# Last state-space outputs split around the last scan, and the turned norm a block later

**Trace summary.** The page is one execution under the profiler, slowest core; times in us unless marked ns, Lnnn a source line. Parts: engine busy times, 40 slices in busy tenths (PEclk is TensorE's granted clock), DMA queues, the critical chain, the costliest instruction groups (busy, mean ns, idle before and its releaser), DMA issues.

```text
span 978.7 us, 18330 instructions; the slowest of 8 cores (969.1 to 978.7 us)
## 1 busy us (share of the span) xinstructions
PE 809.9 (83%) x5894; PEld 445.7 (46%) x5894; DVE 725.8 (74%) x1230; ACT 545.8 (56%) x967; POOL 191.5 (20%) x224
## 2 busy tenths in 40 slices
PE   1789997455644467888889999999999999999996
PEld 1244553344433333444445555555555554444442
DVE  5676888999999246888858999999999994233333
ACT  5475574864762246887857666666666663111111
POOL 1022010000000031000003544454445442000000
PEclk9899999578777678999999999999999999999998
DMA  9975484306357848644421444324444412233334
GB/s 261 325 219 171 119 244 80 73 12 135 70 110 163 196 116 139 184 131 136 145 88 22 55 66 66 40 40 63 65 66 55 66 22 55 86 109 107 122 94 129
DMA packets 77261, 108.76 MB, mean 111 GB/s; under 512 B 14464, under 2 KB 54448, under 8 KB 77168
## 3 DMA queue, kind: packets, MB, share of 16 engines
q1 hardware_dynamic: 44944, 73.05, 27.8%
q0 software_dynamic: 31936, 34.49, 18.7%
q10 hardware_dynamic: 288, 0.06, 0.0%
HBM read 96.85 MB, written 29.66 MB: 129 GB/s over the span
## 4 chain that ended last, share of the span: by engine, by line
PE 41%; DVE 35%; issue 10%; ACT 7%; DMA 4%; SPq 1%; DVEq 1%; POOL 0%; ACTq 0%; POOLq 0%
DVE cv L774 23%; PE wide L749 16%; PE wide L730 6%; PE wide L420 3%; DMA xt<-x 3%; PE wide L576 2%; DVE mm L768 2%; ACT PT L1235 2%; PE wide L434 2%; DVE mm L1052 2%; DVE PT L768 2%; PE wide L639 2%; PE wide L652 2%; PE wide L683 2%; PE psb L364 1%
## 5 line engine op out<-in xcount | busy, mean ns | idle before, releaser
L730 PE MATMUL wide<-h2T,wub 128*128 128x412 bf16 (+1 forms) x1760 | 308.7, 337 | 0.5 <-DVE cv L774 0.5
L774 DVE SCALAR_TENSOR_TENSOR cv<-wide,cw,cv 128x410 f32<-128x410 f32 (+1 forms) x440 | 277.5, 643 | 30.1 <-ACT cv L1235 4.0
L730 PEld LDWEIGHTS wide<-h2T,wub 128*128 128x128 bf16 x1760 | 170.6, 97 | 137.5 <-issue 0.9
L1235 ACT ACTIVATE cv<-wide,cb,cw 128x410 f32<-128x410 f32 (+1 forms) x220 | 151.6, 693 | 98.8 <-PE wide L730 98.6
L749 PE MATMUL wide<-wdn,actT 128*128 128x512 bf16 x704 | 152.1, 379 | 1.8 <-DVE cv L774 1.8
L1640 POOL TENSOR_TENSOR actT<-cv,cv 128x410 bf16<-128x410 f32 (+1 forms) x110 | 116.1, 1055 | 167.5 <-ACT cv L1235 125.7
L749 PEld LDWEIGHTS wide<-wdn,actT 128*128 128x128 bf16 x704 | 68.8, 98 | 85.0 <-issue 2.2
L768 DVE TENSOR_TENSOR x<-wide,x1r 128x512 f32<-128x512 f32 x32 | 21.9, 691 | 97.1 <-DMA x1r<-x_scr 77.1
L1235 ACT ACTIVATE stat<-stat,epsc 128x1 f32<-128x1 f32 x16 | 4.7, 295 | 108.3 <-DVE stat L768 108.3
L1235 ACT ACTIVATE cv<-cv 128x410 f32<-128x410 f32 (+1 forms) x110 | 58.7, 535 | 4.2 <-DVE cv L774 4.2
L420 PE MATMUL wide<-hT,w_in_bf 128*128 128x512 bf16 x224 | 52.4, 379 | 2.9 <-DVE hT L940 2.2
(11 more groups left out here) (185 smaller groups left out, 1196.3 us busy)
## 6 DMA issues: line engine op xcount, KB each, us to landing
xt<-x SPq DMA_DIRECT2D x32, 512.0 KB, 9.1
wub<-w_up POOLq DMA_DIRECT2D x22, 512.0 KB, 9.0
xc<-x SPq DMA_DIRECT2D x17, 512.0 KB, 4.3
x_scr<-x1t POOLq DMA_DIRECT2D x17, 512.0 KB, 5.0
x1r<-x_scr SPq DMA_DIRECT2D x16, 512.0 KB, 4.6
y<-yo SPq DMA_DIRECT2D x32, 256.0 KB, 2.1
wdn<-w_down POOLq DMA_DIRECT2D x22, 256.0 KB, 3.7
wst<-w_in SPq DMA_DIRECT2D x8, 640.0 KB, 16.7
```

The source lines that it names most:

```text
L730: ins = pe.matmul(pf[:, 0:n + 2], wub[(p // 2) % 2 * 2 + gv][:, k, p % 2 * 128:p % 2 * 128 + 128], h2T[:, k, 1 + t0:3 + t0 + n], start=(k ...
L774: v.scalar_tensor_tensor(out=out, in0=a, scalar=s, in1=b, op0=op0, op1=op1).then_inc(dve_done, dve_up(*key))
L1235: a.activation(out=out, in_=in_, func=func, **how).then_inc(act_done, act_up(*key))
```

**Starting point.**

| What | Value |
|---|---|
| Times of three runs | 978.86, 1074.91, 1083.95 us |
| Profiled execution: its own time, and its span | 980.2 us, 978.7 us (slowest core; the cores 969.1 to 978.7) |
| PE (TensorE) busy | 809.9 us, 83% |
| DVE (VectorE) busy | 725.8 us, 74% |
| ACT (ScalarE) busy | 545.8 us, 56% |
| POOL (GpSimd) busy | 191.5 us, 20% |
| PE busy from 313 to 325 us, granted clock | 0.83 us, 0.50 |
| PE busy from 401 to 495 us, granted clock | 79.52 us, 1.00 |
| ScalarE's copy `h2T<-psb` in the attention loop | 17 of them, 1009 ns each |
| Store `y_scr<-Yg`, issue to landing | 3.0 us (median, 303 to 350 us) |

**Computes.**

```python
def s5_bidirectional(u, ...):
    y = d_skip * ug
    for direction, rev in ((0, False), (1, True)):
        bu = einsum('blgc,gpc->blgp', ug, b_bar[direction])
        _, states = lax.associative_scan(_scan_op, (a, bu), reverse=rev, axis=1)
        y = y + real(einsum('gcp,blgp->blgc', cmat[direction], states))
    return y

def reference(...):
    h = rms_norm(x, norm_mix_g); proj = h @ w_in           # q, k, v, u
    attn = window_attention(partial_rope(q), partial_rope(k), v, sink)
    ys = gelu(s5_bidirectional(u, ...))
    ys = ys * sigmoid(ys @ w_glu)
    x = x + concat([rms_norm(attn, g), rms_norm(ys, g)]) @ w_out
    h = rms_norm(x, norm_ffn_g)
    up = depthwise_conv(h @ w_up, conv_w, conv_b)          # width 3
    x = x + (silu(gate) * val) @ w_down
    return rms_norm(x, norm_final_g)
```

**Patch.** For the last chunk the outputs are done in another order (`last_outputs`), and the last scan in halves of two pairs each; the memory areas of `ysgb` and `wst_ssm` change places with others, so that the cast can start when the scan is done. Three of the four tiles of y are cast before the fourth has landed. In the attention loop the turned norm of block n is made one block later, ahead of the mixed projection on TensorE and behind the norm's square on ScalarE.

```diff
-    wst_ssm = Area(nc, 173.5, 190).alloc("wst_ssm", [128, 4, D], F32)
+    ysgb = Area(nc, 180.25, 197.25).alloc("ysgb", [128, 4, 8, NO], BF16)
+    wst_ssm = Area(nc, 110, 127).alloc("wst_ssm", [128, 4, D], F32)
...
-    mx = Area(nc, 110, 173.5)
-    ysgb = mx.alloc("ysgb", [128, 4, 8, NO], BF16)
+    mx = Area(nc, 127, 173.5)
...
+        def near_outputs(c, q):
+            U, T = Ub[c % 2], Tt[c % 2]
+            for e in range(2):
+                g = 2 * q + e
+                py = place["y", c, g]
...
+        def state_outputs(c, q, d):
+            for sub in range(2):
+                for ri in range(2):
+                    for k in range(2):
+                        for e in range(2):
...
+        def last_outputs():
+            pe.wait_ge(act_done, act_at("T0", 3, 1))
+            for q in (0, 1):
+                for e in range(2):
+                    place["y", 3, 2 * q + e] = s_bank("act", "gelu", 3, 2 * q + e)
+                near_outputs(3, q)
+            pe.wait_ge(dve_done, dve_at("P", 3, 0))
+            for q in (0, 1):
+                state_outputs(3, q, 0)
+            pe.wait_ge(dve_done, dve_at("P", 3, 1, 0))
+            for q in (0, 1):
+                state_outputs(3, q, 1)
+            pe.wait_ge(dve_done, dve_at("mm", 3, 1, 1, 3))
+            for e in range(2):
+                place["y", 3, 4 + e] = wide[:, e, :]
+            near_outputs(3, 2)
+            state_outputs(3, 2, 0)
+            for e in range(2):
+                place["y", 3, 6 + e] = s_bank("act", "gelu", 3, 6 + e)
+            near_outputs(3, 3)
+            state_outputs(3, 3, 0)
+            pe.wait_ge(dve_done, dve_at("P", 3, 1))
+            for q in (2, 3):
+                state_outputs(3, q, 1)
...
-                outputs(c)
+                if c < 3:
+                    outputs(c)
+                else:
+                    last_outputs()
...
+            if n >= 4:
+                normed_out(n - 4)
             if n >= 1:
                 mixed_out(n - 1, 0)
...
-            if n >= 3:
-                normed_out(n - 3)
+        normed_out(14)
...
+            if (c, d) == (3, 1):
+                for hf in range(2):
+                    rotated_in(hf)
+                    scanned(0, 2 * hf, 2 * hf + 2, hf)
+                    scanned(1, 2 * hf, 2 * hf + 2, hf)
+                    rotated_out(2 * hf, 2 * hf + 2, *(() if hf else (0,)))
             else:
...
-        v.wait_ge(ys_in, 16 * 32)
+        v.wait_ge(ys_in[0], 16 * 24)
+        v.wait_ge(ys_in[1], 16 * 8)
...
-            if n >= 4:
-                normed_transposed(n - 4)
             if n + 1 < 17:
                 weights(n + 1, n + 2)
             if 2 <= n <= 18:
                 norm_scale(n - 2)
+            if n >= 4:
+                normed_transposed(n - 4)
...
-        g.wait_ge(pe_done, pe_at("y", 3, 7))
         g.wait_ge(dve_done, dve_at("P", 3, 1))
-        g.wait_ge(ys_in, 16 * 32)
+        g.wait_ge(ys_in[0], 16 * 24)
         for t in range(5):
             n8 = slice(64 * t, min(64 * t + 64, NO))
-            g.tensor_copy(out=ysgb[:, :, :, n8], in_=ysJ[:, :, :, n8]).then_inc(pool_done, pool_up("ysgb", t))
+            g.tensor_copy(out=ysgb[:, 0:3, :, n8], in_=ysJ[:, 0:3, :, n8]).then_inc(pool_done, pool_up("ysgb_near", t))
+        g.wait_ge(ys_in[1], 16 * 8)
+        for t in range(5):
+            n8 = slice(64 * t, min(64 * t + 64, NO))
+            g.tensor_copy(out=ysgb[:, 3, :, n8], in_=ysJ[:, 3, :, n8]).then_inc(pool_done, pool_up("ysgb", t))
```

More of the change, by code:

```diff
@@ L302, in build_once @@
     Yg_out = [semaphore(f"Yg_out{i}") for i in range(NYG)]
-    ys_in = semaphore("ys_in")
+    ys_in = [semaphore(f"ys_in{i}") for i in range(2)]
     w_late = semaphore("w_late")
@@ L552, in chunk_inputs @@
                 ins.then_inc(pe_done, pe_up("bu", c, d, hf, ri))
+        def near_outputs(c, q):
[3 more added lines that the diff above has]
+                py = place["y", c, g]
+                pe.matmul(py[:, 0:NO].rearrange("p (s n) -> p s n", s=2), flat(T[:, 0, g, :, :]),
+                          U[:, g, 0:NO].rearrange("p (n s) -> p s n", s=2), start=True, stop=False, skip_group_check=True)
+                pe.matmul(py[:, NC16:NO], flat(T[:, 1, g, :, :]), U[:, g, 0:NO:2], start=False, stop=False,
+                          skip_group_check=True)
+                pe.matmul(py[:, 0:NC16], flat(T[:, 2, g, :, :]), U[:, g, 1:NO:2], start=False, stop=False,
+                          skip_group_check=True)
+        def state_outputs(c, q, d):
[3 more added lines that the diff above has]
+                        for e in range(2):
+                            g = 2 * q + e
+                            _, rows, at = half_of(g)
+                            last = d == 1 and ri == 1 and k == 1
+                            ins = pe.matmul(place["y", c, g][:, NC16 * sub:NC16 * sub + NC16],
+                                            flat(Wc[c][rows, d, q, ri, 8 * sub:8 * sub + 8, :]),
+                                            Pr[d][rows, 2 * ri + k, q, :], start=False, stop=last, tile_position=at,
+                                            skip_group_check=True)
+                            if last and sub == 1:
+                                ins.then_inc(pe_done, pe_up("y", c, g))
         def outputs(c):
@@ L556, in outputs @@
             pe.wait_ge(act_done, act_at("T0", c, 1))
-            U, T, W = Ub[c % 2], Tt[c % 2], Wc[c]
             for q in range(4):
                 for e in range(2):
[L560 to L581, removed]
@@ new lines, in outputs @@
+                    place["y", c, 2 * q + e] = s_bank("act", "gelu", c, 2 * q + e)
+                near_outputs(c, q)
+                state_outputs(c, q, 0)
+                state_outputs(c, q, 1)
+        def last_outputs():
[22 more added lines that the diff above has]
+                state_outputs(3, q, 1)
@@ L599, in tensor_program @@
                 chunk_inputs(c + 1, 1, 1)
-        ps_s.left([("dve", "mm", 3, 1, 1, 3), max(pst.emptied[0:2])])
+        ps_s.left([("act", "gelu", 3, 5), ("act", "gelu", 3, 7)])
         psq.left(pst.emptied[2:4])
@@ L1028, in chunk_scan, with rotated_in @@
             m = [t[:, :, 0:n] for t in mm]
-            v.wait_ge(act_done, act_at("tab", c, d))
-            for hf in range(2):
+            def rotated_in(hf):
                 qs = slice(2 * hf, 2 * hf + 2)
@@ L1047, in chunk_scan, with scanned @@
                 tt(m[2][:, qs], m[2][:, qs], m[3][:, qs], SUB, "wi", c, d, hf)
-            for ri in range(2):
-                after("wr" if ri == 0 else "wi", c, d, 1)
-                for q in range(4):
+            def scanned(ri, q0, q1, hf):
+                after("wr" if ri == 0 else "wi", c, d, hf)
+                for q in range(q0, q1):
                     rho = prm[:, P_R16, 16 * d + 4 * c + q:16 * d + 4 * c + q + 1].to_broadcast([128, n])
@@ L1053, in chunk_scan, with rotated_out @@
                                          op0=MUL, op1=ADD).then_inc(dve_done, dve_up("z", c, d, ri, q))
-            if d == 0:
-                zr, zi, cs, sn = (t[:, :, 0:n - 1] for t in (mm[1], mm[3], cosC[0], sinC[0]))
-                to = [Pr[0][:, k, :, 1:n] for k in range(4)]
-            else:
[L1058 to L1067, removed]
+            def rotated_out(q0, q1, *part):
+                qs = slice(q0, q1)
+                if d == 0:
+                    zr, zi, cs, sn = (t[:, qs, 0:n - 1] for t in (mm[1], mm[3], cosC[0], sinC[0]))
+                    to = [Pr[0][:, k, qs, 1:n] for k in range(4)]
+                else:
+                    zr, zi, cs, sn = (t[:, qs, 119:255][:, :, ::-1] for t in (mm[1], mm[3], cosC[1], sinC[1]))
+                    to = [Pr[1][:, k, qs, :] for k in range(4)]
+                if c:
+                    v.wait_ge(pe_done, pe_at("y", c - 1, 7))
+                after("z", c, d, 0, q1 - 1)
+                tt(to[0], zr, cs, MUL, "P0", c, d, *part)
+                tt(to[3], zr, sn, MUL, "P3", c, d, *part)
+                after("z", c, d, 1, q1 - 1)
+                tt(to[2], zi, cs, MUL, "P2", c, d, *part)
+                stt(to[1], zi, -1.0, sn, MUL, MUL, "P", c, d, *part)
+            v.wait_ge(act_done, act_at("tab", c, d))
+            if (c, d) == (3, 1):
[4 more added lines that the diff above has]
+                    rotated_out(2 * hf, 2 * hf + 2, *(() if hf else (0,)))
+            else:
+                rotated_in(0)
+                rotated_in(1)
+                scanned(0, 0, 4, 1)
+                scanned(1, 0, 4, 1)
+                rotated_out(0, 4)
         for i in range(2):
@@ L1595, in gpsimd_program @@
         g.dma_start(out=wglu_bf[:], in_=wglu_d.rearrange("(k p) f -> p k f", p=128)).then_inc(w_late, 16)
-        g.wait_ge(pe_done, pe_at("y", 3, 7))
         g.wait_ge(dve_done, dve_at("P", 3, 1))
-        g.wait_ge(ys_in, 16 * 32)
+        g.wait_ge(ys_in[0], 16 * 24)
         for t in range(5):
             n8 = slice(64 * t, min(64 * t + 64, NO))
```

(7 more changed lines are left out.)

**Outcome.** Faster: a run takes 1.0% less time than it did.

The changed kernel took 968.94 us (median of four runs, 967.99 to 970.74). Against the kernel before the ratio is 0.9899, 95% interval 0.9886 to 0.9912: 1.0% faster, about 10 us. In some executions of any of these kernels the cores of one die or of both run slower at a lower granted clock, as in two of the three times listed for the kernel before; every ratio leaves such executions out, every mean leaves such cores out, and the time to compare with is then 979 us.

What follows compares the result with a forecast made beforehand. It took TensorE's wait for the last scan, backed-up transfers and the attention loop's chain through ScalarE's copy as the bounds; 979 - 7 (gates) - 6 (attention loop) = 966 us, range 957 to 974.

Steps and rivals of the forecast that it cites:

- 7 us around the last scan: Last scan to gates: outputs moved inside the scan and the narrower cast start the gates at 343 instead of 350, 7 us.
- 6 us in the attention loop: Attention loop: moving ScalarE's 1.0 us copy off the exponential's path saves 0.5 us per block over about 12 blocks.
- its fear: Attention loop: the transposes, now ahead of the mixed output on TensorE, add 0.45 us to each block.
- The forecast's worst case of 985 us: Whole kernel: y lands no earlier behind the backlog, transposes add 0.45 us per block, the split scan 1 us.
- start at 343: Gates after the last scan: predicted to start at 343 instead of 350, the narrower cast included.
- the full 11 us of compute: Last scan: by compute alone the last GELU would end about 11 us earlier; not all expected at the gates.
- 10 us were allowed from 333 to the gates: Behind the last scan: transfers backed up until about 333, gates starting at 343.
- 1 us to VectorE's smaller pieces: Last scan: VectorE does the same work in smaller pieces, priced at 1 us of added time.
- The 350 that the forecast started from: Gates in the kernel before: they begin at 350.20 in the timeline the prediction read.

**Why the prediction was right in direction and too large around the last scan.**

Measured: 1.0% faster (ratio 0.9899, interval 0.9886 to 0.9912), about 10 us. Forecast: 13 us, as 7 us around the last scan and 6 us in the attention loop. Read from the traces, the first brought 3 to 4 us and the second 7.4 us, so part of the first miss was made up by the second, which is luck.

**The main cause of the gain is the place of one copy on ScalarE.** In the attention loop ScalarE copied the turned norm (1.0 us) ahead of the exponential on which mask and values of the next block wait. Behind the norm's square it is off that path, and a block takes 7.1 us instead of 7.6 us. The forecast said so and put 6 us on it, 0.5 us in each of about 12 blocks; twelve blocks gave 6.3 us, and 1.1 us more came from the loop's ends, which the forecast did not count. With this part alone on the kernel before the ratio was 0.9919, and the stretch from the gates to the up-projection fell from 156.1 us to 149.0 us, so 7 us (7.4 us in the whole change). With the copy alone put back in the changed kernel the period was 7.62 us again and that stretch took 155.0 us.

**TensorE's move saves next to nothing but is needed.** The forecast had TensorE's transposes of the turned norm go into its wait for the attention output, and its fear was that they would delay each block by 0.45 us there. They did not: that wait was 0.47 us long in the kernel before, the transposes fill it, and the mixed projection follows them at once. (The forecast's worst case of 985 us adds this delay and 1 us for the split to 979 us, and leaves out the 6 us of the copy; with all three the sum is about 979 us.) With the transposes at their old place and the copy late, they waited for the copy to empty their bank, the period grew to 9.67 us and the kernel took 1.022 of the time before. The forecast had not seen this dependence.

**The step that failed is the 7 us around the last scan; it brought 3 to 4 us.** The forecast had the gates of the slowest core start at 343; they started at 346.3 (347.8 to 343.8 us in the mean of the cores). Counted from the end of the last scan, the gates came after 25.2 and 23.6 us in two traces with the old order of the outputs, and after 20.5 to 21.8 us in four with the new one. The forecast's reason for not counting the full 11 us of compute held: the first two stores of y, issued at 320, landed at 332.6 and 333.0, as forecast, because they were issued behind loads of 0.9 MB and more that were still on their way. In the kernel before, the first store was issued 8.9 us later and landed at 333.7, so the earlier issue brought almost nothing for this store. With the loads of `g_fin` and of the first part of `vaug` (the attention's values) issued behind y instead, the first store landed 4.9 us after the scan instead of 9.4 us, the gates started 17.2 us after it instead of 21.8 us, and the ratio was 0.9848. The two loads account for 2.3 us of that earlier landing; the rest is in part the spread between executions. What the forecast left too small is what follows that landing: 10 us were allowed from 333 to the gates, and it took 13.3 us. The last two GELUs waited for the first stores to free one of six `Yg` buffers (6.3 us of ScalarE's time, not in the forecast); four more stores and the loads between them were issued one after another until 336; the last store took 4.0 us, its load back 5.3 us, and the cast 0.6 us. Issuing all stores of y before its loads back didn't cure it: the last load went out sooner but took 7.6 us, and the gates came 21.1 us after the scan, no gain beyond the spread.

**The split of the scan was priced too high.** The forecast gave 1 us to VectorE's smaller pieces. From the first rotation ahead of the last scan to its first operation behind it VectorE took 14.4 us before and 14.7 us after on every core, so 0.3 us.

**A start on one core is not the start of the kernel.** The 350 that the forecast started from belonged to the last of eight cores. The mean was 347.8, and another core was last after the change, so that the slowest core gained 9.5 us where the mean core gained 11.0 us.

Open: how much of the 21.8 us between scan and gates would fall if the 2.8 MB of q and k were out of the way as well was not tried.

**What to carry to other kernels.**

When compute is moved forward so that transfers start earlier, look at what the DMA queue holds at the new time: here the first store was issued 8.9 us earlier and landed 1.1 us earlier, when that backlog was through, and every wait for a buffer or a semaphore behind it is counted from there. In a software-pipelined loop on several engines, ask of every operation whether something on the loop's cycle stands behind it in its engine's order; one copy of 1.0 us that nobody waited for cost half a microsecond in each block. When such an operation is moved later, move its producer with it if they share a bank: the copy moved without the transposes made the kernel 2.2% slower than before the change.

**What the runs showed of the hardware that was not expected.**

- A store of 136 KB took 12.6 us from issue to landing behind a load that took 12.8 us, and 3 to 4 us where little was ahead of it. Issued 3.6 us earlier with 0.9 MB less ahead, it still took 12.8 us: its landing moved, its duration did not.
- The first store of y landed 0.4 us behind the load issued last ahead of it, whether it was issued 7.8 us after that load (at 328.8) or 0.5 us after it (at 319.9).
- Eight loads of 136 KB issued 0.5 us apart landed about 1.1 us apart.
- Splitting eight scans and four rotations (128x544) into two rounds of half the pairs cost VectorE 0.3 us in all. The scans took 4.76 us in one row and 2 x 2.43 us in two; the four rotations took 2.5 us at 544 columns and 1.4 us at 272, twice.
